# Tile 0's transposes, first query and first key scores ahead of tile 1's, and four rows' V parts summed by VectorE

## The chip, the cores and the metric

The kernel runs on one core of one Trainium2 chip. The metric is device time in microseconds (us) of one launch, the median over several runs. The engines are called as in the profile: PE (TensorE), DVE (VectorE), ACT (ScalarE), POOL (GpSimd) and SP (SyncE), the last of which only issues transfers.

## The reference

Two transformer layers run one after the other on 256 tokens of width 1024, all in float32. The first has two gated linear attention mixers and then a PEER feed-forward block, and the second is a block with four branches. The change lies in the PEER block, which for each token scores two sets of 128 keys for each of 8 heads, takes 16 experts per head, and gathers two vectors of 1024 numbers for each expert:

```python
def block(xb):
    q = (xb @ w_q).reshape(PEER_BLOCK, PEER_HEADS, 2, PEER_HALF)
    s = jnp.einsum('thpd,hpnd->thpn', q, sub_keys).astype(jnp.float32)
    s_top, i_top = lax.top_k(s, PEER_TOPK)
    ...
    best, pos = lax.top_k(cand, PEER_TOPK)
    expert = jnp.take_along_axis(cand_idx, pos, axis=-1)
    g = jax.nn.softmax(best, axis=-1)
    act = jax.nn.gelu(jnp.einsum('td,thkd->thk', xb, u[expert]), approximate=False)
    return jnp.einsum('thk,thkd->td', (g * act).astype(xb.dtype), v[expert])
```

`xb` is the normalised state `hn`, and the result is added to the state `h`.

## The kernel before

The tokens are two tiles of 128, one token per partition. The PEER block has 256 *rows*: row `k` is one expert for each of the 128 tokens of tile `k // 128`, so rows 0 to 127 belong to tile 0, sixteen to a head. One row is one indirect transfer by POOL (line 805), 128 pieces of 8 KB (the expert's U and V vectors side by side), 1 MB in all.

The chain of the block is this. The attention part leaves the state in `resid`. DVE scales it to `scaled_p` (line 1428), PE transposes the 16 chunks of 128 by 128 (line 2105, bank by chunk pair, both tiles side by side), and ACT and DVE copy them out to `actT`, four chunks of 256 columns each (lines 852 and 1280). Then PE makes the query of each of the 8 heads, `query_features` (line 1899, 16 matmuls of 256 columns, one for each half of the query and chunk), ACT copies it out (`out_query`, line 904), PE multiplies it by the keys (`key_scores`, line 2120), and ACT copies the scores to `ssb` (`out_scores`, line 987). DVE's `search` (lines 1444 to 1502) turns the scores of one tile and one head into 16 row indices. The weights of the queries come through SP (line 684) into five homes, of which those of queries 5, 6 and 7 are loaded when queries 0, 1 and 2 are done.

Once a search has its indices, POOL issues rows in order. For each row that has landed, DVE multiplies its U part by `hn` and sums (`dot_rows`, line 1548), ACT makes the weight (`weigh`: Gelu at line 1011, product with the softmax at 1014, and for the pair of rows two matrices `diag` with the weight on the diagonal at 1019), and PE adds the weighted V part into PSUM, `weighted_rows` (line 2129, two matmuls of 512 columns for each row). Rows go through ACT and PE in *batches* of two.

**Homes.** A row needs a place in SBUF of 8 KB per partition. The table `FIRST_ROW` says from which row on each of 17 homes may be used. Rows 0 to 3 have the four `early` homes, 4 `ring5`, 5 `query1`, 6 `mixT`, 7 `ring3` (free after query 3) and 8 `ring4` (free after query 4). Rows 9 to 12 use the `early` homes again, 13 `ring5`, 14 `query1`, 15 `ring3`, 16 `ring4`, and 17 to 19 `early0` to `early2`. Rows 20 to 23 go to `ring2`, `actT`, `query0` and `keys`, which are free only after query 7 (`query_used(PH - 1)`) or the last key scores:

```python
home_ready = {"ring3": query_used(3), "ring4": query_used(4), "ring5": (wout_done, 4), "ring2": query_used(PH - 1),
              "actT": query_used(PH - 1), "query0": (sub_done, PH), "query1": (group_done, group_no["mk0"] + 1), "keys": (sub_done, PH),
```

A home that has held a row is free when that row's batch is through PE (`v_done`). POOL issues strictly in the order of the rows, so one that waits holds back all behind it.

**Order.** Each engine's order is written out by hand. PE runs query `i`, the key scores of head `i - 1`, and from `i = 4` on two batches, before query `i + 1`; ACT runs the copies of query `i` and of the scores `i - 1`, and from `i = 3` to 6 two calls of `weigh`:

```python
for i in range(PH):
    query_features(i)
    ...
    if 4 <= i < PH - 1:
        weighted_rows(2 * i - 8)
        weighted_rows(2 * i - 7)
```

ACT's loop calls `weigh(2 * i - 6)` and `weigh(2 * i - 5)` there, so at each `i` it is two batches ahead of what PE adds. DVE runs the searches of heads 0 and 1 first, and then for each head `j` four dot products, the softmax of a pair of heads, four dot products, the search of head `j + 2` and the other eight.

Of the kernel before, what the change touches and what calls it, by code (L numbers as in the profile page):

```python
# [33 lines left out]
PH = 8  # L34
# [8 lines left out]
ROWS = NT * SLOTS  # L43
BATCH_ENDS = [*range(BATCH, ROWS - BATCH + 1, BATCH), ROWS - 1, ROWS]
# [72 lines left out]
def build(nc, t, out):  # L117
    ctx = ExitStack()
    with ctx:
# [143 lines left out]
        o_done = sem("o_done")  # L263
        osq_done = sem("osq_done")
# [13 lines left out]
        diag_done = sem("diag_done")  # L278
# [141 lines left out]

        def home_free(name):

            return batch_of(rows_in[name][-1]) + 1
# [225 lines left out]
        def _(sp):  # L649
# [35 lines left out]
            sp.wait_ge(v_done, batch_of(rows_in["mixT"][0]) + 1)  # L685
# [41 lines left out]
        def _(pool):  # L727
# [49 lines left out]
            for n in range(NT):  # L777
# [5 lines left out]
                          "actT": query_used(PH - 1), "query0": (sub_done, PH), "query1": (group_done, group_no["mk0"] + 1), "keys": (sub_done, PH),  # L783
# [7 lines left out]
            for k in range(ROWS):  # L791
# [36 lines left out]
        def _(act):  # L828
# [143 lines left out]
            for n in range(NT):  # L972
                act.wait_ge(o_done, n + 1)
                act.activation(sqtmp[:, n], ps[:, 4 + 2 * n:6 + 2 * n, :].rearrange("p b n -> p (b n)"), ACT.Square).then_inc(osq_done, 1)
# [7 lines left out]
            copy_out_T(8, actT, C_N2)  # L982

            def out_scores(i):

                act.wait_ge(sub_done, i + 1)
                act.activation(ssb[:, :, 2 * i:2 * i + 2].rearrange("p n a j -> p n (a j)"), ps[:, 2, :].rearrange("p (n m) -> p n m", n=NT), ACT.Copy).then_inc(sub_out, 1)
# [17 lines left out]
            def weigh(b):  # L1005
# [14 lines left out]
                ins.then_inc(diag_done, 1)  # L1020
# [233 lines left out]
        def _(dve):  # L1254
# [152 lines left out]
            for n in range(NT):  # L1407
                dve.wait_ge(osq_done, n + 1)
# [20 lines left out]
            copy_out_T(8, actT, C_N2)  # L1429
            iota16 = iota[:, 0:TOP]  # L1430
            dve.wait_ge(gain_loaded_then_used, 16)
            for k in range(2):
                dve.wait_ge(actT_done[k], 16)
            dve.wait_ge(scaled_done, 4)
            mark(dve.tensor_tensor(hn_ps[0], scaled_p[:, 0], gain_row, ALU.mult))

            def search(n, h0, count, signalled):
# [4 lines left out]
                dve.wait_ge(sub_out, h0 + count)  # L1442
# [73 lines left out]
            def add_peer(n):  # L1516

                dve.wait_ge(v_done, (BATCHES_0, BATCHES)[n])
# [33 lines left out]

            search_head(0)
            search_head(1)
            for j in range(NT * PH):
# [302 lines left out]
        def _(pe):  # L1858
# [31 lines left out]

            def query_features(i):

                pe.wait_ge(wq_loaded[i % WQ_HOMES], wq_loads(i))
                w = wq_view(i)
                g = f"wq{i // 2}{i % 2}"
                bank_free(g)
                for a in range(2):
                    for c in range(KC):
                        ins = pe.matmul(ps[:, gbank(g), a * T:(a + 1) * T], w[:, c, a * P:(a + 1) * P], actT[:, c, :], start=(c == 0), stop=(c == KC - 1))  # L1899
                ins.then_inc(group_done, 1)  # L1900
# [150 lines left out]
            for n in range(NT):  # L2051
# [7 lines left out]
                ins.then_inc(o_done, 1)  # L2059
# [42 lines left out]
            for n in range(NT):  # L2102
                pe.wait_ge(scaled_done, 2 + n + 1)
                for c in range(KC):
                    ins = pe.transpose(ps[:, 4 + c // 2, (c % 2) * T + n * P:(c % 2) * T + (n + 1) * P], scaled_p[:, n, c * P:(c + 1) * P], ident[:])
                    if n == NT - 1 and c % 2:
                        ins.then_inc(transposed, 1)
                if n == 0:
                    memory(14, 16)
            for k in range(2):  # L2110
                pe.wait_ge(actT_done[k], 16)

            def key_scores(i):

                pe.wait_ge(group_out, group_no[f"wq{i // 2}{i % 2}"] + 1)
                if i:
                    pe.wait_ge(sub_out, i)
                for n in range(NT):
                    for a in range(2):
                        ins = pe.matmul(ps[:, 2, (2 * n + a) * P:(2 * n + a + 1) * P], query_T(i)[:, a, n * P:(n + 1) * P], keysT[:, 2 * i + a], start=True, stop=True)  # L2120
                ins.then_inc(sub_done, 1)

            def weighted_rows(b):

                pe.wait_ge(diag_done, b + 1)
                for k in rows_of(b):
                    n, s = k // SLOTS, k % SLOTS
                    for half in range(2):
                        ins = pe.matmul(ps[:, 4 + 2 * n + half, :], diag[:, s % DIAGS], row_home[home_of[k]][:, D + half * TILE:D + (half + 1) * TILE],  # L2129
                                        start=(s == 0), stop=(s == SLOTS - 1))  # L2130
                ins.then_inc(v_done, 1)

            for i in range(PH):
                query_features(i)
                if i == 0:
                    pe.wait_ge(cols_then_mem_loaded, 80)
                if i < 2:
                    key_scores(i)
# [6 lines left out]
            for b in range(2 * PH - 10, BATCHES):  # L2145
# [369 lines left out]
```

## Time and profile before

| | before |
|---|---|
| median of 3 runs | 1242.96 us (1242.66 to 1243.34) |
| the profiled execution's own time | 1242.78 us |
| its span, first to last instruction | 1241.0 us |
| PE busy | 1095.7 us (88%) |
| DVE busy | 802.8 us (65%) |
| ACT busy | 493.3 us (40%) |
| POOL busy | 293.6 us (24%) |
| bytes moved by the DMA engines | 364.01 MB, 268.45 MB of them gathered rows |

The span is the profile's clock: 0 is the first instruction. The profiled execution took 1.78 us more than its span and 0.18 us less than the median. The busy shares are means over a program of several stages with different limits, so they don't say what limits the stage of the change. A row of the timeline has its start, its length, the instruction with what it writes and reads, and in brackets how long the engine stood idle before it and what ended that. PE's float32 matmuls show as two records each, and the modelled end of one lies some 0.16 us past the start of the next.

### The profile page before, as it was taken

Reading aid. Unit: us, or ns where it says so; the run is one execution under the profiler, and the core shown is the slowest. Engines: PE = TensorE matmul, PEld = TensorE weight load, DVE = VectorE, ACT = ScalarE, POOL = GpSimd, SP = SyncE. Lnnn points to the kernel's source line nnn. Section 1 sums busy time; section 2 is a strip of 40 time slices with the busy share of each in tenths; the row PEclk is TensorE's granted clock in tenths of the full one; section 3 lists DMA queues with packets and bytes.
Section 4 is the critical chain, followed back from the end, with each engine's and each line's share of the span. In section 5 each row is a group of like instructions: output and inputs, shape, how many; then the busy total and the mean of one; then the engine's idle time right before and its main releaser. Section 6 shows DMA issues by size and latency. Waiting matters only on the chain.

```text
span 1241.0 us, 13610 instructions
## 1 busy us (share of the span) xinstructions
PE 1095.7 (88%) x4932; PEld 740.0 (60%) x4932; DVE 802.8 (65%) x1713; ACT 493.3 (40%) x1046; POOL 293.6 (24%) x313
## 2 busy tenths in 40 slices
PE   9999999999977868788398676887999999999997
PEld 9888877654433323233143232334988988888886
DVE  6587546656776677756875677454776655756574
ACT  5657323224232332232242423223477343574433
POOL 1054103243354333434152533420001000000001
PEclk9999999999989988988699888899999999999999
DMA  5543269999999999999999999997344233443622
GB/s 210 203 171 136 86 204 357 361 421 421 421 422 421 421 421 422 420 422 421 409 421 422 421 421 421 421 422 296 136 170 144 109 126 140 160 172 137 237 78 110
DMA packets 61844, 364.01 MB, mean 293 GB/s; under 512 B 6848, under 2 KB 17360, under 8 KB 20304
## 3 DMA queue, kind: packets, MB, share of 16 engines
q0 software_dynamic: 36864, 268.45, 52.2%
q1 hardware_dynamic: 24448, 94.48, 21.4%
q8 instruction: 39, 0.64, 0.2%
q10 hardware_dynamic: 464, 0.20, 0.1%
q14 instruction: 29, 0.24, 0.1%
HBM read 361.01 MB, written 2.10 MB: 293 GB/s over the span
## 4 chain that ended last, share of the span: by engine, by line
PE 60%; DMA 21%; DVE 9%; issue 4%; ACT 2%; POOL 2%; DVEq 0%; POOLq 0%; ACTq 0%
PE ps L1966 19%; PE ps L2129 17%; DMA big<-in_uv,big 12%; PE ps L1932 10%; DMA ring<-in_uv,big 9%; PE ps L1899 4%; PE ps L2017 2%; DVE lo L1304 2%; DVE big L1548 1%; PE ps L1862 1%; POOL big L805 1%; ACT hi L883 1%; PE ps L2120 1%; POOL ring L805 1%; DVE ring L1548 1%
## 5 line engine op out<-in xcount | busy, mean ns | idle before, releaser
L2129 PE MATMUL ps<-big 128*128 128x512 f32 x540 | 268.0, 643 | 88.7 <-ACT big L1019 82.2
L2129 PEld LDWEIGHTS ps<-big 128*128 128x128 f32 x540 | 109.6, 207 | 236.7 <-issue 137.0
L1548 DVE CUSTOM_DVE_ANT_0 big<-big,ps 128x1024 f32<-128x1024 f32 x135 | 163.0, 1220 | 116.6 <-DMA big<-in_uv,big 113.5
L1966 PE MATMUL ps<-hi,x 128*128 128x512 f32 x704 | 225.2, 394 | 1.6 <-DVE lo L1304 1.4
L1304 DVE TENSOR_TENSOR lo<-raw,hi 128x2048 fp32r<-128x2048 f32 x60 | 140.5, 2344 | 72.3 <-ACT hi L883 72.0
L2129 PE MATMUL ps<-ring,big 128*128 128x512 f32 x356 | 167.9, 609 | 21.2 <-ACT big L1019 21.2
L805 POOL DMA_INDIRECT big<-in_uv,big x135 | 128.5, 952 | 232.9 <-PE ps L2129 165.5
L1548 DVE CUSTOM_DVE_ANT_0 ring<-ring,ps 128x1024 f32<-128x1024 f32 x89 | 107.6, 1220 | 74.9 <-DMA ring<-in_uv,big 74.9
L1966 PEld LDWEIGHTS ps<-hi,x 128*128 128x128 f32 x704 | 132.2, 188 | 30.3 <-issue 2.2
L1011 ACT ACTIVATE big<-big 128x2 f32<-128x2 f32 x129 | 25.9, 201 | 293.8 <-DVE big L1548 289.7
L883 ACT ACTIVATE hi<-raw 128x2048 fp32r<-128x2048 f32 x60 | 114.6, 1910 | 69.8 <-PE ps L1966 42.9
L1966 PE MATMUL ps<-lo,x 128*128 128x512 f32 x352 | 137.2, 390 | 0.0
L2129 PEld LDWEIGHTS ps<-ring,big 128*128 128x128 f32 x356 | 68.5, 196 | 111.5 <-issue 80.4
L1019 ACT ACTIVATE big<-ident,big 128x128 f32<-128x128 f32 x256 | 88.9, 394 | 67.1 <-PE ps L2129 63.1
L805 POOL DMA_INDIRECT ring<-in_uv,big x89 | 83.6, 940 | 126.6 <-PE ps L2129 95.9
L1932 PE MATMUL ps<-x,hi 128*128 128x256 f32 x544 | 99.3, 285 | 1.0 <-DVE lo L1304 0.8
L1932 PEld LDWEIGHTS ps<-x,hi 128*128 128x128 f32 x544 | 84.6, 192 | 1.7 <-DVE lo L1304 1.2
L1932 PE MATMUL ps<-x,lo 128*128 128x256 f32 x272 | 77.0, 283 | 0.0
L1014 ACT ACTIVATE big<-big 128x1 f32<-128x1 f32 x256 | 61.6, 287 | 38.0 <-DVE big L1513 33.9
L1966 PEld LDWEIGHTS ps<-lo,x 128*128 128x128 f32 x352 | 66.2, 188 | 12.8
L1899 PE MATMUL ps<-actT,ring 128*128 128x256 f32 x256 | 56.5, 380 | 1.2 <-ACT actT L852 1.2
L1899 PEld LDWEIGHTS ps<-actT,ring 128*128 128x128 f32 x256 | 48.4, 190 | 9.1 <-ACT actT L852 1.5
(371 smaller groups left out, 1357.9 us busy)
## 6 DMA issues: line engine op xcount, KB each, us to landing
raw<-in_pieces SPq DMA_DIRECT2D x61, 1024.0 KB, 4.8
ring<-in_peer_w_q SPq DMA_DIRECT2D x8, 1024.0 KB, 9.9
big<-in_up SPq DMA_DIRECT2D x4, 2048.0 KB, 8.6
big<-in_uv,big POOLq DMA_INDIRECT x135
ring<-in_w_mem_kv SPq DMA_DIRECT2D x2, 1024.0 KB
ring<-in_uv,big POOLq DMA_INDIRECT x89
resid<-in_x SPq DMA_DIRECT2D x2, 512.0 KB, 4.8
raw<-in_pieces SPq DMA_DIRECT2D x2, 512.0 KB, 9.1
```

The lines of the kernel that those rows point to most:

```text
L805: pool.indirect_dma_start(out=row_home[name], out_offset=None, in_=t["uv"], in_offset=bass.IndirectOffsetOnAxis(ap=idx[:, n, s:s + 1], axi ...
L883: act.activation(part_of(hi2, name), raw_piece(name), ACT.Copy).then_inc(piece_hi, 1)
L1011: link(act.activation(gel[:, n, now], dots[:, n, now], ACT.Gelu))
L1014: ins = act.activation(wcol[:, n, s:s + 1], gel[:, n, s:s + 1], ACT.Copy, scale=gsoft[:, n, s:s + 1])
L1019: ins = act.activation(diag[:, s % DIAGS], ident[:], ACT.Copy, scale=wcol[:, n, s:s + 1])
L1304: dve.tensor_tensor(part_of(lo2, name), raw_piece(name), part_of(hi2, name).bitcast(F32), ALU.subtract).then_inc(piece_lo, 1)
L1548: ins = dve.tensor_tensor_reduce(out=row, in0=row, in1=hn_ps[n], scale=1.0, scalar=0.0, op0=ALU.mult, op1=ALU.add, accum_out=dots[:, n, s: ...
L1899: ins = pe.matmul(ps[:, gbank(g), a * T:(a + 1) * T], w[:, c, a * P:(a + 1) * P], actT[:, c, :], start=(c == 0), stop=(c == KC - 1))
L1932: ins = pe.matmul(o, a, b, start=(c == 0 and k == 0), stop=(c == chunks - 1 and k == 2))
L1966: ins = pe.matmul(o, a, b[:, c], start=(s == 0 and c == 0 and k == 0), stop=(s == 1 and c == HALF - 1 and k == 2))
L2017: ins = pe.matmul(ps[:, 4 + 2 * tau + PLACE[h] // 4, at:at + P // 2], k[rows, f, tok], later_half(q[rows, f, tok], m), start=True, stop=True)
L2129: ins = pe.matmul(ps[:, 4 + 2 * n + half, :], diag[:, s % DIAGS], row_home[home_of[k]][:, D + half * TILE:D + (half + 1) * TILE], start=(s ...
```

## The change

**Start of the block.** The transposes go to the banks by tile (banks 4 and 5 for tile 0, 6 and 7 for tile 1), and the copies out are of 128 columns, DVE's chunks 0 to 3 and ACT's 4 to 7 (`copy_hn` on ACT). PE transposes tile 0, makes query 0 of tile 0 alone (16 matmuls of 128 columns), transposes tile 1, makes the key scores of head 0 of tile 0, and then query 0 of tile 1. The scores of head 0 of tile 1 follow query 1. DVE's scaled `hn` of tile 0 (line 1435 before), which lies in banks 6 and 7, comes after the first search.

**Rows 0 to 3.** Their V parts are no longer added by PE. ACT makes their weights without the matrices, and DVE adds weight times V to `resid[:, 0]`, two `scalar_tensor_tensor` instructions of 128 by 1024 for each pair of rows (`sum_pair`). The homes of these rows are free at `pair_summed`. The batches of PE start at batch 2, and its loop over the heads has now batches `2 * i - 6` and `2 * i - 5`. ACT's loop is not changed in that. Head 0's part of DVE's loop has another order: dot products of rows 0 and 1, softmax, rows 2 and 3, sum of the first pair, rows 4 and 5, sum of the second, rows 6 and 7, search of head 2, rows 8 to 15.

The core of the diff:

```diff
+VECTOR_ROWS = 4
+PAIRS = VECTOR_ROWS // 2
...
+        def summed(b):
+
+            return (pair_summed, b + 1) if b < PAIRS else (v_done, b - PAIRS + 1)
...
-                    pool.wait_ge(v_done, batch_of(earlier[-1]) + 1)
+                    pool.wait_ge(*summed(batch_of(earlier[-1])))
...
+                if b < PAIRS:
+                    ins.then_inc(weighed_then_diag_done, 1)
+                    return
                 link(ins)
-                if rows[-1] >= DIAGS:
-                    act.wait_ge(v_done, batch_of(rows[-1] - DIAGS) + 1)
+                if rows[-1] - DIAGS >= VECTOR_ROWS:
+                    act.wait_ge(*summed(batch_of(rows[-1] - DIAGS)))
...
             out_memory("mk0")
-            for i in range(PH):
+            act.wait_ge(o_then_query_done, NT + 1)
+            out_tile_query(0).then_inc(osq_then_query_out, 1)
+            copy_hn(1)
+            out_tile_scores(0)
+            act.wait_ge(group_done, group_no["wq00"] + 1)
+            out_tile_query(1).then_inc(group_out, 1)
+            for i in range(1, PH):
                 out_query(i)
+                if i == 1:
+                    out_tile_scores(1)
...
+            def sum_pair(b):
+
+                dve.wait_ge(weighed_then_diag_done, b + 1)
+                for k in rows_of(b):
...
+                    ins = dve.scalar_tensor_tensor(resid[:, 0], row_home[home_of[k]][:, D:2 * D], wcol[:, 0, k:k + 1], resid[:, 0], ALU.mult, ALU.add)
...
             search_head(0)
+            dve.wait_ge(gain_loaded_then_used, 16)
+            for k in range(2):
+                dve.wait_ge(actT_done[k], 16)
+            dve.wait_ge(scaled_done, 4)
+            mark(dve.tensor_tensor(hn_ps[0], scaled_p[:, 0], gain_row, ALU.mult))
             search_head(1)
...
+                if j == 0:
+                    dot_rows(0, 2)
+                    softmax(0)
+                    for b in range(1, PAIRS):
+                        dot_rows(2 * b, 2 * b + 2)
+                        sum_pair(b - 1)
+                    dot_rows(VECTOR_ROWS, VECTOR_ROWS + 2)
+                    sum_pair(PAIRS - 1)
+                    dot_rows(VECTOR_ROWS + 2, 8)
+                    search_head(2)
+                    dot_rows(8, TOP)
+                    continue
...
+            transpose_hn(0)
+            memory(14, 16)
+            for k in range(2):
+                pe.wait_ge(actT_done[k], 14)
+            pe.wait_ge(wq_loaded[0], wq_loads(0))
+            bank_free("wq00")
+            query_products(0, slice(0, P)).then_inc(o_then_query_done, 1)
+            transpose_hn(1)
+            pe.wait_ge(cols_then_mem_loaded, 80)
+            pe.wait_ge(osq_then_query_out, NT + 1)
+            tile_scores(0, 0).then_inc(sub_done, 1)
             for k in range(2):
                 pe.wait_ge(actT_done[k], 16)
+            query_products(0, slice(P, T)).then_inc(group_done, 1)
...
-            for i in range(PH):
+            for i in range(1, PH):
                 query_features(i)
...
                 if 4 <= i < PH - 1:
-                    weighted_rows(2 * i - 8)
-                    weighted_rows(2 * i - 7)
+                    weighted_rows(PAIRS + 2 * i - 8)
+                    weighted_rows(PAIRS + 2 * i - 7)
             key_scores(PH - 1)
```

PE's order at the start of the block, before (L2105 are the transposes, L2077 the memory keys, L1899 the queries, L2120 the key scores):

```order
L2105 MATMUL ps<-ident,big 128x128 [waits scaled_done,h_done]
L2105 MATMUL ps<-ident,big 128x128 x7
L2077 MATMUL ps<-big 128x256 x2
L2105 MATMUL ps<-ident,big 128x128 [waits scaled_done]
L2105 MATMUL ps<-ident,big 128x128 x7
L1899 MATMUL ps<-actT,ring 128x256 [waits query_then_mv_loaded0,group_out,actT_by_dve,actT_by_act]
L1899 MATMUL ps<-actT,ring 128x256 x15
L2120 MATMUL ps<-big 128x128 [waits group_out,cols_then_mem_loaded]
L2120 MATMUL ps<-big 128x128 x3
L1899 MATMUL ps<-actT,ring 128x256 [waits group_out,query_then_mv_loaded1]
L1899 MATMUL ps<-actT,ring 128x256 x15
L2120 MATMUL ps<-big 128x128 [waits sub_out,group_out]
```

and with the change (L2179, L2150, L1966 and L2186 in the same roles):

```order
L2179 MATMUL ps<-ident,big 128x128 [waits scaled_done,h_done]
L2179 MATMUL ps<-ident,big 128x128 x7
L2150 MATMUL ps<-big 128x256 x2
L1966 MATMUL ps<-actT,ring 128x128 [waits query_then_mv_loaded0,group_out,actT_by_dve,actT_by_act]
L1966 MATMUL ps<-actT,ring 128x128 x15
L2179 MATMUL ps<-ident,big 128x128 [waits scaled_done]
L2179 MATMUL ps<-ident,big 128x128 x7
L2186 MATMUL ps<-big 128x128 [waits osq_then_query_out,cols_then_mem_loaded]
L2186 MATMUL ps<-big 128x128
L1966 MATMUL ps<-actT,ring 128x128 [waits actT_by_dve,actT_by_act]
L1966 MATMUL ps<-actT,ring 128x128 x15
L1966 MATMUL ps<-actT,ring 128x256 [waits group_out,query_then_mv_loaded1]
```

The 16 matmuls of query 0 with 256 columns have become two times 16 with 128, and tile 1's transposes and tile 0's scores stand between them.

PE's order from query 4 on, before (L2129 are the weighted rows; `big` and `past_actT` are the `early` homes of rows 0 to 3):

```order
L1899 MATMUL ps<-actT,ring 128x256 [waits group_out,tile_loaded1]
L1899 MATMUL ps<-actT,ring 128x256 x15
L2120 MATMUL ps<-big 128x128 [waits sub_out,group_out]
L2120 MATMUL ps<-big 128x128 x3
L2129 MATMUL ps<-big 128x512 [waits diag_done]
L2129 MATMUL ps<-big 128x512 x3
L2129 MATMUL ps<-big 128x512 [waits diag_done]
```

and with the change (L2218 the weighted rows; `ring` and `big` are the homes of rows 4 and 5, and the next pair is rows 6 and 7):

```order
L1966 MATMUL ps<-actT,ring 128x256 [waits group_out,tile_loaded1]
L1966 MATMUL ps<-actT,ring 128x256 x15
L2186 MATMUL ps<-big 128x128 [waits sub_out,group_out]
L2186 MATMUL ps<-big 128x128 x3
L2218 MATMUL ps<-ring,big 128x512 [waits weighed_then_diag_done]
L2218 MATMUL ps<-ring,big 128x512
L2218 MATMUL ps<-big 128x512 x2
L2218 MATMUL ps<-big 128x512 [waits weighed_then_diag_done]
L2218 MATMUL ps<-big 128x512
```

At the same place PE now waits for the matrices of rows 4 to 7 instead of those of rows 0 to 3.

ACT's order at the copies of query 4 and of head 3's scores, before (L904 and L987 the copies, L1011 Gelu, L1014 the weights, L1019 the matrices of rows 4 and 5):

```order
L904 ACTIVATE big<-ps 128x512 [waits group_done]
L987 ACTIVATE big<-ps 128x2x256 [waits sub_done]
L1011 ACTIVATE big<-big 128x2 [waits dot_done]
L1014 ACTIVATE big<-big 128x1 [waits soft_done,act_step]
L1014 ACTIVATE big<-big 128x1
L1019 ACTIVATE big<-ident,big 128x128 [waits v_done,act_step]
L1019 ACTIVATE big<-ident,big 128x128
```

and with the change (L911, L1013, L1037, L1040 and L1048 in the same roles, rows 4 and 5 as well):

```order
L911 ACTIVATE big<-ps 128x512 [waits group_done]
L1013 ACTIVATE big<-ps 128x2x256 [waits sub_done]
L1037 ACTIVATE big<-big 128x2 [waits dot_done]
L1040 ACTIVATE big<-big 128x1 [waits soft_done,act_step]
L1040 ACTIVATE big<-big 128x1
L1048 ACTIVATE big<-ident,big 128x128 [waits act_step]
L1048 ACTIVATE big<-ident,big 128x128
```

ACT makes the matrices of rows 4 and 5 at the same place as before, behind head 3's scores; only the wait for `v_done` at the matrices is gone.

## Rows read from the trace of the kernel before

**Rows 1.** The page, part 2: bandwidth moved by the DMA engines, 40 equal slices of the span.

```profile
GB/s 210 203 171 136 86 204 357 361 421 421 421 422 421 421 421 422 420 422 421 409 421 422 421 421 421 421 422 296 136 170 144 109 126 140 160 172 137 237 78 110
```

**Rows 2.** Windows: busy time by engine, granted clock (PEclk), DMA share and bandwidth.

```profile
core 0: us, PE busy (x) PEld busy (x) DVE busy (x) ACT busy (x) POOL busy (x), PEclk, DMA share, GB/s
186.00:188.00 2.00, 1.31 (x9) 0.89 (x8) 1.83 (x8) 0.60 (x1) 0.00 (x0) 1.00 0.12 19
...
228.00:230.00 2.00, 2.00 (x6) 0.91 (x5) 2.00 (x5) 0.21 (x2) 0.58 (x1) 1.00 0.25 98
230.00:232.00 2.00, 2.00 (x7) 0.81 (x6) 2.00 (x5) 1.17 (x4) 1.30 (x2) 1.00 0.52 86
400.00:605.00 205.00, 147.94 (x298) 62.04 (x296) 141.26 (x393) 57.29 (x197) 72.59 (x76) 0.83 1.01 421
```

**Rows 3.** Timeline of POOL: start, length, instruction, idle time before it and releaser.

```profile
189.82 1.24 POOL L805 DMA_INDIRECT big<-in_uv,big  x1 [22.27 <-DVE big L1502]
...
196.33 1.20 POOL L805 DMA_INDIRECT big<-in_uv,big  x1 [0.30 <-issue]
...
229.42 0.94 POOL L805 DMA_INDIRECT ring<-in_uv,big  x1 [9.05 <-PE ps L2129]
...
254.43 0.94 POOL L805 DMA_INDIRECT ring<-in_uv,big  x1 [4.73 <-PE ps L1899]
```

**Rows 4.** Timeline of DVE, same columns: three of the dot products of gathered rows.

```profile
202.70 1.22 DVE L1548 CUSTOM_DVE_ANT_0 big<-big,ps 128x1024 f32<-128x1024 f32 x1 [1.72 <-DMA big<-in_uv,big]
...
235.08 1.22 DVE L1548 CUSTOM_DVE_ANT_0 ring<-ring,ps 128x1024 f32<-128x1024 f32 x1 [1.94 <-DMA ring<-in_uv,big]
...
261.84 1.22 DVE L1548 CUSTOM_DVE_ANT_0 ring<-ring,ps 128x1024 f32<-128x1024 f32 x1 [1.26 <-DMA ring<-in_uv,big]
```

**Rows 5.** Timeline of PE, transposes to the second query and the last query.

```profile
166.26 1.06 PE L2105 MATMUL ps<-ident,big 128*128 128x128 f32 x8 [0.24 <-DVE big L1428]
167.16 1.03 PE L2077 MATMUL ps<-big 128*128 128x256 f32 x4
...
170.71 7.17 PE L1899 MATMUL ps<-actT,ring 128*128 128x256 f32 x32 [1.22 <-ACT actT L852]
178.66 1.13 PE L2120 MATMUL ps<-big 128*128 128x128 f32 x8 [0.78 <-ACT big L904]
179.63 7.07 PE L1899 MATMUL ps<-actT,ring 128*128 128x256 f32 x32
...
188.38 13.98 PE L1899 MATMUL ps<-actT,ring 128*128 128x256 f32 x64
...
227.27 3.60 PE L2129 MATMUL ps<-big 128*128 128x512 f32 x8
...
247.09 7.07 PE L1899 MATMUL ps<-actT,ring 128*128 128x256 f32 x32
```

**Rows 6.** Timeline of ACT: copies of the transposes, a diagonal pair, scores and weights.

```profile
169.09 1.57 ACT L852 ACTIVATE actT<-ps,cols 128x256 f32<-128x256 f32 x4 [2.45 <-PE ps L2105]
...
219.26 0.69 ACT L1019 ACTIVATE big<-ident,big 128x128 f32<-128x128 f32 x2
...
240.42 0.60 ACT L987 ACTIVATE big<-ps 128x512 f32<-128x512 f32 x1 [0.29 <-PE ps L2120]
240.91 0.20 ACT L1011 ACTIVATE big<-big 128x2 f32<-128x2 f32 x1
241.14 0.48 ACT L1014 ACTIVATE big<-big 128x1 f32<-128x1 f32 x2
```

**Rows 7.** Timeline of DVE: scaled normalised tile 0, and the first search.

```profile
170.74 1.23 DVE L1435 TENSOR_TENSOR ps<-big 128x1024 f32<-128x1024 f32 x1 [0.21 <-ACT actT L852]
...
180.46 0.49 DVE L1444 MAX8 big<-big 128x8 f32<-128x128 f32 x2 [8.48 <-ACT big L987]
```

**Rows 8.** Timeline of PE: two batches of weighted rows behind an idle time.

```profile
283.51 3.44 PE L2129 MATMUL ps<-past_actT,big 128*128 128x512 f32 x4 [2.50 <-ACT big L1019]
...
708.03 1.98 PE L2129 MATMUL ps<-big 128*128 128x512 f32 x4 [2.94 <-ACT big L1019]
```

More of the change, by code:

```diff
@@ L684, in _ @@
                 sp.dma_start(wq_view(i), src).then_inc(wq_loaded[i % WQ_HOMES], 16)
-            sp.wait_ge(v_done, batch_of(rows_in["mixT"][0]) + 1)
+            sp.wait_ge(*summed(batch_of(rows_in["mixT"][0])))
             sp.wait_ge(cols_then_mem_loaded, 80)
@@ L980, in _, with copy_hn, out_tile_scores, out_tile_query @@
                 act.activation(vtok[:, n], resid[:, n], ACT.Square, accum_out=sumsq_h[:, n:n + 1]).then_inc(sumsq_done, 1)
-            copy_out_T(8, actT, C_N2)
+            def copy_hn(n):
+                for j, c in enumerate(range(4, KC)):
+                    act.wait_ge(transposed, 8 + 2 * n + c // 4 + 1)
+                    ins = act.activation(actT[:, c, n * P:(n + 1) * P], ps[:, 4 + 2 * n + c // 4, (c % 4) * P:(c % 4 + 1) * P], ACT.Copy,
+                                         scale=cols[:, C_N2 + c:C_N2 + c + 1])
+                    if j % 2:
+                        ins.then_inc(actT_done[0], 1)
+            copy_hn(0)
+            def out_tile_scores(n):
+                act.wait_ge(sub_done, n + 1)
+                act.activation(ssb[:, n, 0:2].rearrange("p a j -> p (a j)"), ps[:, 2, 2 * n * P:2 * (n + 1) * P], ACT.Copy).then_inc(sub_out, 1)
+            def out_tile_query(n):
+                src = ps[:, 0, :].rearrange("p (a t) -> p a t", a=2)
+                return act.activation(query_T(0)[:, :, n * P:(n + 1) * P], src[:, :, n * P:(n + 1) * P], ACT.Copy)
             def out_scores(i):
-                act.wait_ge(sub_done, i + 1)
+                act.wait_ge(sub_done, i + 2)
                 act.activation(ssb[:, :, 2 * i:2 * i + 2].rearrange("p n a j -> p n (a j)"), ps[:, 2, :].rearrange("p (n m) -> p n m", n=NT), ACT.Copy).then_inc(sub_out, 1)
@@ L1428, in _ @@
                 dve.tensor_scalar(scaled_p[:, n], resid[:, n], rstd_h[:, n:n + 1], None, ALU.mult).then_inc(scaled_done, 1)
-            copy_out_T(8, actT, C_N2)
-            iota16 = iota[:, 0:TOP]
[L1431 to L1435, printed above, removed]
+                for j, c in enumerate(range(4)):
+                    dve.wait_ge(transposed, 8 + 2 * n + c // 4 + 1)
+                    ins = dve.tensor_scalar(actT[:, c, n * P:(n + 1) * P], ps[:, 4 + 2 * n + c // 4, (c % 4) * P:(c % 4 + 1) * P],
+                                            cols[:, C_N2 + c:C_N2 + c + 1], None, ALU.mult)
+                    if j % 2:
+                        ins.then_inc(actT_done[1], 1)
+            iota16 = iota[:, 0:TOP]
             def search(n, h0, count, signalled):
@@ L1441, in search @@
                 halves = [(ssb[:, n, 2 * (h0 + h) + a], srest[:, 2 * h + a], stop_[:, a, h], sidx[:, a, h]) for h in heads for a in range(2)]
-                dve.wait_ge(sub_out, h0 + count)
+                dve.wait_ge(sub_out, h0 + count + (1 if n or h0 else 0))
                 for score, rest, top, index in halves:
@@ L1889, in bank_free, with query_products @@
                     pe.wait_ge(group_out, same[-1] + 1)
+            def query_products(i, tok):
+                o, w = ps[:, i % 2, :].rearrange("p (a t) -> p a t", a=2), wq_view(i)
+                for a in range(2):
+                    for c in range(KC):
+                        ins = pe.matmul(o[:, a, tok], w[:, c, a * P:(a + 1) * P], actT[:, c, tok], start=(c == 0), stop=(c == KC - 1))
+                return ins
             def query_features(i):
                 pe.wait_ge(wq_loaded[i % WQ_HOMES], wq_loads(i))
[L1894 to L1900, printed above, removed]
+                bank_free(f"wq{i // 2}{i % 2}")
+                query_products(i, slice(0, T)).then_inc(group_done, 1)
             FRESH = {"hq0": 0, "dnq0": 16}
@@ L2141, in _ @@
                 if 4 <= i < PH - 1:
-                    weighted_rows(2 * i - 8)
-                    weighted_rows(2 * i - 7)
+                    weighted_rows(PAIRS + 2 * i - 8)
+                    weighted_rows(PAIRS + 2 * i - 7)
             key_scores(PH - 1)
-            for b in range(2 * PH - 10, BATCHES):
+            for b in range(PAIRS + 2 * PH - 10, BATCHES):
                 weighted_rows(b)
```

64 lines of the change are left out of this document (38 added, 26 removed).

## The prediction

> **What bounds the kernel now.** I read the page's bandwidth line first. From the ninth slice to the 27th the DMA engines move some 421 GB/s and hardly waver [rows 1], and the windows of the stage show a DMA share of 1.01 while PE is busy for 148 of 205 us [rows 2]. So the long middle of the program, the gather of the 256 rows, is bound by transfers. No engine's work inside it costs anything, and only two things move its end: when the stream of rows starts, and how long it breaks off.
>
> The windows at its beginning show both. The stream starts at about 187.8 (share 0.12 in 186 to 188), and it breaks off once, with shares of 0.25 and 0.52 from 228 to 232 [rows 2]. With some 0.16 us on either side that hole is 2.6 us. POOL's timeline tells why: it issues row 0 at 189.82, when the first search is done, and row 13 only at 229.42, after 9.05 us of waiting for PE, whose weighted rows free the homes [rows 3]. Row 13's dot product starts at 235.08 [rows 4], so a row that finds the DMA engines empty is ready 235.08 - 229.42 = 5.66 us after its issue. The next gate is query 7: PE runs it from 247.09 to 254.0 [rows 5], POOL issues row 20 at 254.43 [rows 3], and DVE takes it up at 261.84 [rows 4]. That is 7.4 us after the issue, so row 20 still queued behind others. The stream had 7.4 - 5.66 = 1.75 us in hand: row 20 may be issued up to 256.2 without a hole.
>
> That is the frame of the sum. The end moves by what row 20's dot product moves, since all behind it follows at the transfers' own pace, one row in 1.22 + 1.26 = 2.48 us [rows 4]. The new time is the later of two: what the transfers allow, and row 20's issue plus 5.66.
>
> **Part 1, tile 0 first.** Before, tile 0's transposes start at 166.26, the copies wait for tile 1's, and query 0 starts at 170.71 [rows 5]. Now PE goes on from 167.16 with the memory keys, 0.86 us to 168.0. ACT's four copies shrink from 256 to 128 columns. Four of 256 take 1.57, and two of 128 by 128 take 0.69 [rows 6], so I take 1.3 for four, from 167.35 to 168.65. Query 0 of tile 0 is half of 6.9 us, as matmul time goes by columns: 168.65 to 172.1. Tile 1's transposes take 0.9 (to 173.0), and the half scores 0.45 (to 173.45). ACT copies the half query, then waits for the transposes and copies four chunks, 173.15 to 174.4, and then the half scores, to 174.85. The first search starts there and not at 180.46 [rows 7], which is 5.6 us earlier, and row 0 is issued at 184.2 and not 189.8.
>
> Little of that reaches the transfers. Before, the stream began with the weights of query 6, issued when query 1 ended at 186.7 [rows 5]. Now both these weights and row 0 start data at about 186.2, some 2 us behind an issue. The start gains 187.8 - 186.2 = 1.6 us; the rest of the 5.6 was already filled by a load that now has to share with the rows. That load may take its time, as query 6 starts only at about 236.
>
> On PE, the second half of query 0 waits for ACT's copies until 174.45 and ends at 177.9, query 1 at 184.8. The leftover half scores take 0.45, ACT needs 0.6 to copy them, and the scores of head 1 run 186.05 to 186.95. So query 2 starts at 186.95 and not at 188.38 [rows 5], 1.4 us earlier. The second search starts at 187.7 and ends at 196.9. DVE's multiply of 1.23 us [rows 7] that moved behind the first search is hidden: DVE waits there for the scores anyway, until 187.7 against 185.4.
>
> **Part 2, four rows on DVE.** The early homes come free without PE. ACT's first weights need head 2's scores copied and a table loaded, so the first pair is summed at about 204.4 and the second by 211.9, taking one DVE instruction for each row as 1.25 us, by the multiply of the same size [rows 7]; bounds are half and double that, and both leave the end alone, since query 4 gates row 8 until 209. Rows 9 to 12 are then issued by 213, and rows 13 and 14 at 216 in place of 229.4, as the batch of rows 4 and 5 is PE's first. That closes the hole: 2.6 us gained. With 1.6 for the start, the transfers alone would allow an end 4.2 us earlier. In content, PE's work between query 2 and query 7 is unchanged: twelve rows were added there, and twelve are now (4 to 15 in place of 0 to 11). The 6.9 us that PE is spared fall behind query 7, where it waits for rows anyway. The matrices that ACT is spared stood in the same kind of idle time.
>
> **Part 3, the wait that the shift makes.** PE's two batches after query `i` are now the very ones that ACT weighs in the same step, behind the scores that PE has just made. Before, ACT was one step ahead, and PE did not wait there at all. The chain from the end of the scores to the matrices is: copy of the scores, Gelu, weights, two matrices. From the rows that is 0.49 + 0.23 from start to start, 0.51 for the weights with their link, 0.69 for the matrices, and some 0.25 for the hops, together 2.2 us [rows 6]. It comes at queries 4, 5 and 6, so 6.6 us. At query 4 the second batch waits as well. DVE gets to rows 6 and 7 behind both sums and ends them at 214.2, ACT has the matrices at 215.7, and PE would be ready at 215.1, so I add 0.65. What queues behind each wait is the next query, and behind query 7 stand rows 20 to 23.
>
> Before, query 2's start to query 7's end was 254.0 - 188.4 = 65.6 us with no wait in it. Now it is 65.6 + 6.6 + 0.65 = 72.9, and query 7 ends at 186.95 + 72.9 = 259.8. POOL issues row 20 at 260.2, and its dot product starts at 260.2 + 5.66 = 265.9, against 261.84. **The sum is +4.1 us.** The transfers run dry at about 253.5 and start again at 262, so a hole of 8 to 9 us takes the place of one of 2.6.
>
> The four sums on DVE raise one more question. POOL's issues stretch beside DVE instructions with two SBUF inputs: 1.20 us at 196.33, when the search's products ran, against 0.94 elsewhere [rows 3], which costs 0.26. [...] By the row, four issues at 0.26 are 1.0 us. Neither reaches the sum, since these rows run 8 us ahead of the gate at row 20.
>
> **Rivals.**
>
> *The head start wins.* If ACT's weights were ready at PE's batches, or the waits overlapped work, query 7 would end at 252.6, row 20 would be issued at 253.0 and be ready at 258.6, 3.2 us earlier than before: 1239.8. It decides at row 20's issue at 256.2, which leaves 3.3 us for all waits together; below that the change gains. For it speaks that twelve weighted rows are unchanged and PE starts 1.4 us earlier; against it, the order of ACT's instructions, which is fixed. Chance 0.14.
>
> *The waits are real but shorter.* With 1.5 us each and nothing at the second batch, query 7 ends at 257.1, and row 20 is ready at 263.2, so +1.3: 1244.3. Chance 0.17.
>
> *The clock falls in the waits.* PE's granted clock fell at 283.51 behind an idle time of 2.50 us, and a row took 3.44 us in place of 1.72 (two rows in 3.60 less the overlap of 0.16 [rows 5]), but it did not behind 2.94 us at 708.03 [rows 8]. That is half the clock, 1.2 for 2.4 GHz. My waits are 2.0 us as a profile shows them. Each one that drops the clock costs 1.7 more, one to three of them +5.8 to +9.2: 1248.8 to 1252.2. Chance 0.12.
>
> *The change does nothing to the gate.* If the transfers were not dry at row 20 because loads fill them, row 20 would queue as before. The loads of the memory values are 3 MB, and in my count they already run before 253.5; chance in the second rival.
>
> **How the numbers follow.** The forecast has 0.57, for +2.5 to +5.5 us, where the ends come from query 7's end being off by 1.5 us either way. The sum is made against the profiled execution of 1242.8 us (its span of 1241.0 and 1.8 around it), 0.2 under the median, and I predict the median: 1243.0 + 4.1 = 1247.1. The forecast's own range is 1245.4 to 1248.6. The wide one leaves out the full head start and most of the slow clock: 1240.0 to 1250.5. A measurement of this kernel can tell about 0.2% from no change, 2.5 us. Slower is 0.57 + 0.12 = 0.69, faster 0.14, and between them 0.17.
>
> **What would show it.** In the profile after: the first search starts at about 174.9 and row 0 is issued at 184.2; no hole at 228 to 232, and one of 8 us from about 253 with POOL waiting for query 7 until 260; idle times of PE of some 2.0 us before the weighted rows after queries 4, 5 and 6, ended by ACT's matrices, and one of 0.6 in between; row 20's dot product at 266. I am wrong if query 7 ends before 257, if PE does not wait for ACT after queries 4 to 6, or if the DMA share stays at 1.0 through 253 to 262.

## The result and the profile after

The changed kernel takes 1251.27 us in the median of 6 runs (1249.42 to 1254.59), against 1243.9 us (1242.66 to 1245.07, 6 runs) before. The medians differ by 7.4 us. The ratio is 1.0064, with a 95% interval of 1.0053 to 1.0074, which is 7.9 us slower (6.6 to 9.2). The prediction said 4.1 us slower, with 1250.5 us as the upper end of its range. The profiled execution took 1251.33 us, with a span of 1249.6.

Not all of the difference between the two profiled executions belongs to the change. The first transpose of the PEER block starts at 166.26 us before and at 167.89 after, with the same instructions ahead of it. In the nine profiled executions of this study that start lies between 165.9 and 168.3, in no relation to the edits. So I count inside the block, from that transpose to the start of row 255's dot product: 692.40 us before (858.66 less 166.26), and 698.89 us after (866.78 less 167.89). **The block became 6.5 us longer.** From there to the end it is 382.3 and 382.8 us.

The page's bandwidth line of the changed kernel:

```profile
GB/s 209 199 173 135 85 202 395 410 246 422 420 413 421 422 421 421 421 420 422 421 412 422 420 422 421 422 421 303 140 173 151 102 136 135 152 180 141 236 72 114
```

The slice of 246 GB/s, the ninth, stands where before there was 421 [rows 1]. The windows show what it is:

```profile
core 0: us, PE busy (x) PEld busy (x) DVE busy (x) ACT busy (x) POOL busy (x), PEclk, DMA share, GB/s
188.00:190.00 2.00, 2.00 (x14) 1.87 (x15) 0.28 (x2) 0.60 (x1) 1.62 (x2) 1.00 0.87 249
190.00:192.00 2.00, 2.00 (x11) 1.77 (x10) 1.90 (x13) 0.00 (x0) 1.39 (x3) 1.00 1.15 411
228.00:230.00 2.00, 1.90 (x13) 1.60 (x11) 2.00 (x5) 0.66 (x2) 0.00 (x0) 1.00 1.03 416
252.00:254.00 2.00, 2.00 (x6) 0.92 (x5) 1.23 (x2) 0.00 (x0) 0.00 (x0) 1.00 0.46 174
254.00:262.00 8.00, 8.00 (x34) 6.20 (x33) 0.00 (x0) 0.00 (x0) 0.00 (x0) 1.00 0.00 1
264.00:266.00 2.00, 1.13 (x8) 0.97 (x8) 0.00 (x0) 0.69 (x2) 1.08 (x3) 1.00 0.59 131
```

The hole at 228 [rows 2] is gone, and the DMA engines stand still from 252.9 to 264.8. The times in that sentence come from the shares of 0.46 and 0.59 in their windows. POOL's timeline has the first row, row 13, row 16 and row 20:

```profile
185.74 2.03 POOL L812 DMA_INDIRECT big<-in_uv,big  x1 [16.57 <-DVE big L1539]
...
217.56 0.94 POOL L812 DMA_INDIRECT ring<-in_uv,big  x1 [0.39 <-PE ps L2218]
...
236.40 0.94 POOL L812 DMA_INDIRECT ring<-in_uv,big  x1 [13.09 <-PE ps L2218]
...
263.18 0.94 POOL L812 DMA_INDIRECT ring<-in_uv,big  x1 [21.68 <-PE ps L1966]
```

Row 13 is issued 49.7 us behind the first transpose and not 63.2 as in [rows 3]. Row 20 waits 21.68 us for PE's query 7 and is issued 95.3 us behind the transpose and not 88.2. On PE:

```profile
167.89 1.06 PE L2179 MATMUL ps<-ident,big 128*128 128x128 f32 x8 [0.24 <-DVE big L1465]
...
170.19 3.84 PE L1966 MATMUL ps<-actT,ring 128*128 128x128 f32 x32 [0.36 <-ACT actT L993]
...
176.13 10.75 PE L1966 MATMUL ps<-actT,ring 128*128 128x128 f32 x64 [0.78 <-ACT actT L993]
...
188.89 13.98 PE L1966 MATMUL ps<-actT,ring 128*128 128x256 f32 x64
...
210.51 1.05 PE L2186 MATMUL ps<-big 128*128 128x128 f32 x8
213.58 1.98 PE L2218 MATMUL ps<-ring,big 128*128 128x512 f32 x4 [2.02 <-ACT big L1048]
...
218.40 1.98 PE L2218 MATMUL ps<-big 128*128 128x512 f32 x4 [1.12 <-ACT big L1048]
...
231.91 1.98 PE L2218 MATMUL ps<-ring,big 128*128 128x512 f32 x4 [2.02 <-ACT big L1048]
...
248.86 1.98 PE L2218 MATMUL ps<-past_actT,big 128*128 128x512 f32 x4 [2.01 <-ACT big L1048]
...
255.83 7.07 PE L1966 MATMUL ps<-actT,ring 128*128 128x256 f32 x32
...
267.71 3.58 PE L2218 MATMUL ps<-ring,big 128*128 128x512 f32 x4 [2.02 <-ACT big L1048]
```

The rows at 213.58, 231.91 and 248.86 are the first weighted rows after queries 4, 5 and 6, each behind an idle time of 2.0 us that ACT's matrices (L1048) end. Before, the trace has no idle time of PE between 188.38 and query 7's end; behind the scores of query 4's step the weighted rows followed at once:

```profile
210.00 1.05 PE L2120 MATMUL ps<-big 128*128 128x128 f32 x8
210.89 5.32 PE L2129 MATMUL ps<-big 128*128 128x512 f32 x12
```

ACT's timeline at the first of them shows the chain of copy, Gelu, weights and matrices, as priced from [rows 6]:

```profile
211.60 0.60 ACT L1013 ACTIVATE big<-ps 128x512 f32<-128x512 f32 x1 [0.29 <-PE ps L2186]
212.09 0.20 ACT L1037 ACTIVATE big<-big 128x2 f32<-128x2 f32 x1
212.32 0.48 ACT L1040 ACTIVATE big<-big 128x1 f32<-128x1 f32 x2
212.84 0.69 ACT L1048 ACTIVATE big<-ident,big 128x128 f32<-128x128 f32 x2
```

DVE, from the multiply of `hn` to the dot products of rows 7, 20 and 21:

```profile
185.44 1.23 DVE L1611 TENSOR_TENSOR ps<-big 128x1024 f32<-128x1024 f32 x1
...
215.64 1.22 DVE L1587 CUSTOM_DVE_ANT_0 ring<-ring,ps 128x1024 f32<-128x1024 f32 x1 [0.63 <-DMA ring<-in_uv,big]
...
268.87 1.22 DVE L1587 CUSTOM_DVE_ANT_0 ring<-ring,ps 128x1024 f32<-128x1024 f32 x1 [15.00 <-DMA ring<-in_uv,big]
...
272.47 1.22 DVE L1587 CUSTOM_DVE_ANT_0 actT<-actT,ps 128x1024 f32<-128x1024 f32 x1 [2.37 <-DMA actT<-in_uv,big]
```

Row 20's product starts 5.69 us after its issue, and row 21's 3.60 us later, not 2.48 as before [rows 4]. From row 21 on the two kernels run alike: to row 255 it is 594.3 us in both.

### The profile page after: what moved, and what is told of

Same layout as the page of the kernel before. It is cut to its first block, busy times and chain, and to the rows that moved or that the text cites. A ratio compares the mean times of both kernels' runs of the same rounds, so it can differ in the third digit from the quotient of the medians.

```text
span 1249.6 us, 13654 instructions
## 1 busy us (share of the span) xinstructions
PE 1095.1 (88%) x4948; PEld 741.5 (59%) x4948; DVE 807.0 (65%) x1721; ACT 492.4 (39%) x1048; POOL 293.8 (24%) x313
## 4 chain that ended last, share of the span: by engine, by line
PE 59%; DMA 22%; DVE 10%; issue 4%; ACT 2%; POOL 2%; DVEq 0%; POOLq 0%; ACTq 0%
PE ps L2039 19%; PE ps L2218 17%; DMA ring<-in_uv,big 10%; PE ps L2005 10%; DMA big<-in_uv,big 9%; PE ps L1966 3%; DMA past_actT<-in_uv,big 3%; PE ps L2090 2%; DVE lo L1341 1%; DVE big L1587 1%; PE ps L1932 1%; POOL big L812 1%; DVE ring L1587 1%; ACT hi L890 1%; PE ps L2153 1%
## 5 line engine op out<-in xcount | busy, mean ns | idle before, releaser
L2218 PE MATMUL ps<-big 128*128 128x512 f32 x528 | 263.0, 645 | 90.0 <-ACT big L1048 90.0
L2218 PEld LDWEIGHTS ps<-big 128*128 128x128 f32 x528 | 106.9, 206 | 235.5 <-issue 127.4
L2218 PE MATMUL ps<-ring,big 128*128 128x512 f32 x356 | 170.7, 618 | 26.6 <-ACT big L1048 26.6
L1037 ACT ACTIVATE big<-big 128x2 f32<-128x2 f32 x129 | 25.9, 200 | 291.2 <-DVE big L1587 290.2
L2218 PEld LDWEIGHTS ps<-ring,big 128*128 128x128 f32 x356 | 69.7, 199 | 118.4 <-issue 82.6
L1048 ACT ACTIVATE big<-ident,big 128x128 f32<-128x128 f32 x252 | 87.5, 394 | 58.1 <-PE ps L2218 53.8
L1040 ACT ACTIVATE big<-big 128x1 f32<-128x1 f32 x256 | 61.6, 287 | 36.2 <-DVE big L1550 32.1
L1966 PE MATMUL ps<-actT,ring 128*128 128x256 f32 (+1 forms) x288 | 56.8, 357 | 1.1 <-ACT actT L993 1.1
L1966 PEld LDWEIGHTS ps<-actT,ring 128*128 128x128 f32 x288 | 49.5, 190 | 8.7 <-ACT actT L993 1.7
```

What stands on the lines that cost most here:

```text
L1037: link(act.activation(gel[:, n, now], dots[:, n, now], ACT.Gelu))
L1966: ins = pe.matmul(o[:, a, tok], w[:, c, a * P:(a + 1) * P], actT[:, c, tok], start=(c == 0), stop=(c == KC - 1))
```

## The experiments

Theory A is the prediction's: PE's waits for ACT delay query 7, and with it row 20. Against it stand B (the new start of the block costs), C (DVE's sums or POOL's port cost), D (PE's late work costs whatever the homes) and E (the loss needs the early start, which drains the rows). Each kernel has a profile, and 5 rounds of timing against the kernel before. Of each I give the ratio with its interval, and the block's length less the 692.40 us of before.

| run | ratio to before (95%) | block | row 20 issued |
|---|---|---|---|
| changed kernel | 1.0064 (1.0053 to 1.0074) | +6.5 | +7.1 |
| tile 0 first only | 0.9995 (0.9987 to 1.0004) | -1.1 | -1.1 |
| vector rows only | 1.0076 (1.0062 to 1.009) | +9.4 | +10.2 |
| weights before the copies | 1.0027 (1.0016 to 1.0038) | +4.0 | +4.2 |
| other homes for rows 20 to 23 | 0.9989 (0.998 to 0.9997) | -1.2 | -3.2 |
| batches one step later | 0.995 (0.9937 to 0.9963) | -5.5 | -8.0 |
| vector rows, one step later | 0.9972 (0.9963 to 0.9981) | -2.8 | -6.9 |
| batches later, `hn` after the second search | 0.9947 (0.9934 to 0.9961) | -5.8 | -8.0 |

The last column is the issue of row 20, counted from the first transpose, against the 88.17 us of before.

**The parts alone.** The first run keeps the start of the change and lets PE add all rows:

```diff
-VECTOR_ROWS = 4
+VECTOR_ROWS = 0
```

(with two conditions on `PAIRS`, so that nothing waits for sums that are not made).

> Only the start of the change: tile 0 first, and all 256 rows added by PE as before. Theory A (the loss is PE's wait for ACT's weights at queries 4 to 6, which delays query 7 and with it row 20): PE waits nowhere there, query 2 starts some 1.1 us earlier counted from the first transpose, and so does all behind it; the hole before row 13 stays. 0.5 to 2 us faster than the kernel before. Theory B (the restart of the block itself costs, by the first row's issue being held at POOL and by halved queries): 2 us or more slower than before.

The block is 1.1 us shorter (median 1243.85 us), and PE waits for ACT nowhere after queries 4 to 6. The time can't be told from before (its interval includes 1), but the profile has the 1.1 us where they were expected, at query 2 and at row 20. So theory B, which had 2 us or more of loss, falls. The hole before row 13 is still there:

```profile
228.00:230.00 2.00, 2.00 (x6) 0.93 (x5) 2.00 (x3) 1.03 (x5) 0.30 (x1) 1.00 0.05 20
230.00:232.00 2.00, 2.00 (x6) 0.92 (x5) 1.26 (x4) 0.84 (x4) 1.58 (x2) 1.00 0.47 70
```

The second run has only the other part, put on the kernel before.

> The other part of the change alone: rows 0 to 3 summed by DVE and PE's batches shifted by two, with the start of the block as before. Theory A: PE waits some 2.0 us after queries 4, 5 and 6 and 1 us within the first pair, query 7 ends some 7.5 us later than before, row 20's dot product comes 6 us later and row 21's one more: 5 to 8 us slower than before, ratio 1.004 to 1.0065. Theory E (the loss needs the early start, which alone drains the rows): within 2 us of before.

It is 9.4 us longer in the block (median 1252.82 us), more than either end that I gave. So the loss needs no early start, and theory E falls. What I had left out shows on PE:

```profile
213.67 3.27 PE L2167 MATMUL ps<-ring,big 128*128 128x512 f32 x4 [2.98 <-ACT big L1029]
216.74 2.33 PE L2167 MATMUL ps<-big 128*128 128x512 f32 x4
219.50 1.98 PE L2167 MATMUL ps<-big 128*128 128x512 f32 x4 [0.44 <-ACT big L1029]
```

The idle time before the first pair is 2.98 us here, as its dot products come later. Behind it the two rows take 5.4 us (213.67 to 219.07) and not 3.6: the granted clock fell to its lower level, as it did in [rows 8] behind 2.50 us. Taking those 1.8 us off, as an estimate, the two parts, -1.1 and +7.6, give the +6.5 of the whole. The first wait is 1.0 us longer here than in the changed kernel and the one inside the pair 0.7 shorter, so they nearly cancel.

**Where PE waits.** This run moves ACT's weights ahead of its copies:

```diff
             for i in range(1, PH):
+                if 3 <= i < PH - 1:
+                    weigh(2 * i - 6)
+                    weigh(2 * i - 5)
                 out_query(i)
...
                     out_scores(i - 1)
-                    if i < PH - 1:
-                        weigh(2 * i - 6)
-                        weigh(2 * i - 5)
```

> The changed kernel with ACT's two weigh calls of heads 3 to 6 ahead of the copies of the query and the scores. Theory A: PE's idle times of 2.0 us after queries 5 and 6 go, those after query 4 hardly change (rows 6 and 7 are late on DVE), query 7 ends 4.3 us earlier and so does the end: 4 to 4.5 us faster than the changed kernel, about 1.0025 to 1.003 of the kernel before. Theory C (the loss lies in DVE's sums and in POOL's port, not in PE's waits): no gain over the changed kernel, 1.006 of before.

The waits after queries 5 and 6 are gone, as 229.87 and 244.54 show, which follow on scores without an idle time:

```profile
210.94 1.98 PE L2218 MATMUL ps<-ring,big 128*128 128x512 f32 x4 [0.93 <-ACT big L1048]
...
216.84 2.63 PE L2218 MATMUL ps<-big 128*128 128x512 f32 x4 [2.19 <-ACT big L1048]
219.26 2.97 PE L2218 MATMUL ps<-ring,big 128*128 128x512 f32 x4
...
229.87 1.88 PE L2218 MATMUL ps<-ring,big 128*128 128x512 f32 x4
...
244.54 1.88 PE L2218 MATMUL ps<-past_actT,big 128*128 128x512 f32 x4
```

But the gain is 2.5 us in the block, not 4.3. The wait inside the first pair grew to 2.19 us, and behind it two rows took 5.2 us (216.84 to 222.07) and not 3.6, again the clock. Query 7 is done 2.9 us earlier than in the changed kernel and the last row 2.5; where the other 0.4 us went is open. By the medians the gain is 4.4 us, as I had expected, but that holds only because the changed kernel is slower by its median than by its profile (see below). Theory C, with no gain, falls.

The next run leaves ACT alone and gives PE its old step behind:

```diff
                 if 4 <= i < PH - 1:
-                    weighted_rows(PAIRS + 2 * i - 8)
-                    weighted_rows(PAIRS + 2 * i - 7)
+                    for b in (2 * i - 8, 2 * i - 7):
+                        if b >= PAIRS:
+                            weighted_rows(b)
             key_scores(PH - 1)
-            for b in range(PAIRS + 2 * PH - 10, BATCHES):
+            for b in range(2 * PH - 10, BATCHES):
```

> The changed kernel with PE's batches at their old places: none after query 4, batches 2 and 3 after query 5, 4 and 5 after query 6, the rest behind query 7. Theory A: PE does not wait for ACT there, query 7 ends near 244 and no hole stands before row 20; the transfers alone set the end, 3 to 5 us faster than the kernel before (ratio 0.996 to 0.9975). Theory C: the sums on DVE still cost, at least 1.003 of before.

PE's timeline, and POOL's issue of row 20:

```profile
211.33 7.07 PE L1966 MATMUL ps<-actT,ring 128*128 128x256 f32 x32
218.24 1.05 PE L2186 MATMUL ps<-big 128*128 128x128 f32 x8
219.13 1.88 PE L2218 MATMUL ps<-ring,big 128*128 128x512 f32 x4
...
240.66 7.07 PE L1966 MATMUL ps<-actT,ring 128*128 128x256 f32 x32
...
248.00 0.94 POOL L812 DMA_INDIRECT ring<-in_uv,big  x1 [4.73 <-PE ps L1966]
```

Query 5 follows on the scores at once, nothing waits for ACT, and row 20 is issued at 248.0. The windows show no hole, neither the old one nor the new:

```profile
core 0: us, PE busy (x) PEld busy (x) DVE busy (x) ACT busy (x) POOL busy (x), PEclk, DMA share, GB/s
228.00:230.00 2.00, 2.00 (x11) 1.77 (x10) 2.00 (x5) 1.38 (x5) 0.00 (x0) 1.00 1.01 418
254.00:262.00 8.00, 8.00 (x22) 3.84 (x21) 3.69 (x6) 3.15 (x12) 4.64 (x5) 1.00 1.00 418
```

At a median of 1238.79 us this kernel is faster than both, by 6.2 us against before by the ratio, which is more than the 3 to 5 us that I gave. Query 7 ends at 247.6 and not near 244, which costs nothing here. Everything else of the change is still in it, the sums on DVE included, so theories B and C fall with it.

The edit does two things, though. It ends PE's waits, and it puts four more rows behind query 7, 6.9 us of PE's work. Row 20 is issued 15.1 us earlier than in the changed kernel, counted from the first transpose, and the waits with their slower first rows are some 8.2 of that. With the waits gone alone, I estimate row 20's issue at 87.1 us behind the transpose and its data at 92.8; DVE takes it up at 89.3 here. So this run does not show that the waits alone make up the 12 us between +6.5 and -5.5.

**Where the wait costs.** This run keeps the changed kernel's waits and takes the gate away from row 20:

```diff
-... "ring2": 20, "actT": 21, "query0": 22, "keys": 23,
+... "ring2": 24, "actT": 25, "query0": 26, "keys": 27,
```

> The changed kernel, with the four homes that query 7 frees given to rows 24 to 27, so that rows 20 to 23 take homes that rows 12 to 15 free. PE's waits of 2.0 us stay all the same. Theory A in full (a wait of PE costs only through the gate at row 20): the hole of 10 us from 253 shrinks to some 1 to 3 us, and the time is 6 to 10 us under that of the changed kernel, 0.996 to 1.001 of before. Theory D (PE's late work costs by itself, whatever the homes): within 2 us of the changed kernel, 1.005 or more of before.

PE has the same idle times of 2.02 us three times and 1.11 once, and query 7 ends as late. But row 20 is issued 10.4 us sooner, counted from the first transpose, and waits for PE's rows and not for query 7. The hole is down to 1.5 us in all:

```profile
247.10 1.98 PE L2218 MATMUL ps<-past_actT,big 128*128 128x512 f32 x4 [2.02 <-ACT big L1048]
...
251.07 0.94 POOL L812 DMA_INDIRECT past_actT<-in_uv,big  x1 [11.34 <-PE ps L2218]
...
250.00:252.00 2.00, 2.00 (x6) 0.83 (x5) 1.05 (x1) 0.00 (x0) 0.93 (x1) 1.00 0.58 216
252.00:254.00 2.00, 2.00 (x6) 0.88 (x5) 0.17 (x2) 0.00 (x0) 0.95 (x2) 1.00 0.67 154
254.00:262.00 8.00, 8.00 (x41) 6.94 (x39) 2.46 (x4) 0.60 (x1) 2.46 (x3) 1.00 1.00 412
```

The block is 7.7 us shorter than in the changed kernel and 1.2 shorter than before (median 1242.4 us). Theory D, which had at most 2 us of gain, falls. It is the home of row 20 through which most of PE's lateness reaches the end. Not all: the block is still 4.3 us longer than with the batches one step later. Row 21's dot product comes 2.0 us later than there, behind the small hole, and row 30's 4.0 later: row 24 now waits for query 7, is issued at 261.41, and from 262 to 270 the engines move 336 to 373 GB/s and not 420. So this kernel has two weaker gates, not none.

**The rest of the sum.** Vector rows with the batches one step later, and the old start:

> As the run with the vector rows only, with PE's batches at their old places. Theory A: no wait of PE, no hole before row 13 and none before row 20; the start is that of before, so the gain is the hole of 2.6 us: 0.997 to 0.9985 of before. Theory C (DVE's sums cost in the gather): 1.000 or more.

The block is 2.8 us shorter, the old hole of 2.6 and little else (median 1240.4 us). The new start is therefore worth 2.7 us where no gate hides it: -5.5 against -2.8.

Last, POOL's first issue. In the changed kernel it takes 2.03 us, at 185.74, and starts 0.3 us into DVE's multiply of `hn` at 185.44. This run moves the multiply, on top of the batches one step later:

```diff
             search_head(0)
-            mark(dve.tensor_tensor(hn_ps[0], scaled_p[:, 0], gain_row, ALU.mult))
             search_head(1)
+            link(dve.tensor_tensor(hn_ps[0], scaled_p[:, 0], gain_row, ALU.mult))
```

(its waits move with it).

> The run with the batches one step later, with DVE's multiply that makes the scaled hn of tile 0 behind the second search and not behind the first. If that multiply, with two SBUF inputs, holds back POOL's first issue (2.03 us long in the changed kernel, begun 0.3 us after the multiply), then the first issue takes 0.9 to 1.3 us here, the stream of rows starts 0.7 to 1.1 us earlier from the first transpose, and the last row comes 0.5 to 1.2 us earlier than in that run: 0.994 to 0.995 of before. If the first issue is long for another reason, it stays at 2.0 us and the time at 0.995.

```profile
186.13 1.24 POOL L812 DMA_INDIRECT big<-in_uv,big  x1 [16.57 <-DVE big L1539]
```

The issue is down to 1.24 us, so the multiply had held it back by 0.8. The Trainium skill ("SBUF — State Buffer", section "SBUF: two separate sides") says that a DVE instruction with two SBUF inputs and a GpSimd operation that reads SBUF, as this issue reads its indices, lock each other out: whichever starts first has the shared pair of ports to its end. The 0.8 us agree, as 0.9 us of the multiply were left when the issue began. The sums do not show so full a lock: beside them two issues took 1.17 and 1.02 us, against 0.94. Of the 0.8 only 0.3 reach the last row, 686.61 against 686.90 us, and the timing can't tell the two kernels apart (median 1236.96 us). I had expected 0.5 to 1.2 us at the last row, so the issue's length was forecast rightly and its worth was not.

Two things have no result: a longer wait of PE in the changed kernel, as a dose of the cause (planned, with copies of the scores made three times), and a second profile of the changed kernel itself. Up to row 0's issue the block is stable, 17.85 to 17.86 us behind the first transpose in all six kernels with the new start; for the waits behind it that is not shown. The changed kernel's six times spread over 5.2 us, where those of before spread over 2.4. A fall of the clock in an early wait, in some executions and not in the profiled one, would do that, and no run tells.

## Why the prediction fell short

**The mechanism was right, and two terms of its sum were too small.** PE waits for ACT's matrices after queries 4, 5 and 6, query 7 ends later, rows 20 to 23 have no home until then, and a hole before row 20 takes the place of the one before row 13. The rival with no waits is false for this kernel; the run with the batches one step later removes the waits, and four rows ahead of query 7 with them. Three terms were mis-sized: two of them made the loss larger, by 2.4 us of the 6.5 in the block, and the third made the hole longer.

*Query 7's end: 1.3 us too early.* I had row 20 issued 93.9 us behind the first transpose, and it was 95.3. The three waits behind the scores came out as priced. The one inside the first pair was to be 0.65 us and was 1.12 as shown, some 1.3 from start to start, since row 7's data came 0.63 us after DVE was ready for them (215.64 above); the first row behind each idle time takes 0.1 us more, four times; and query 2 started 0.3 us later.

*"All behind it follows at the transfers' own pace": 1.1 us missing.* This is the step that failed, as the sum allowed nothing for it. A row that meets idle DMA engines is ready 5.69 us after its issue, as predicted (5.66), but the next one comes 3.60 us later and not 2.48. The runs with a hole before row 20 agree: 3.67 us with the weights before the copies, 3.76 with the vector rows only, 3.26 with the other homes. In the run with no hole it is 2.49. The trace of before had it too: row 13's product starts at 235.08 [rows 4], and row 14's 3.56 us later:

```profile
238.64 1.22 DVE L1548 CUSTOM_DVE_ANT_0 big<-big,ps 128x1024 f32<-128x1024 f32 x1 [2.33 <-DMA big<-in_uv,big]
```

Why the second transfer behind a hole is slow, no run shows. The move to the end is row 21's, +6.5, and not row 20's, +5.4.

*The transfers' side.* I allowed an end 4.2 us earlier if no gate stood, and it is 5.5. The start of the stream was worth 2.7 us and not 1.6. From 190 to 192 the changed kernel moves 411 GB/s where the kernel before moves 273:

```profile
190.00:192.00 2.00, 2.00 (x11) 1.77 (x10) 1.93 (x14) 0.00 (x0) 1.70 (x2) 1.00 0.92 273
192.00:194.00 2.00, 2.00 (x11) 1.74 (x11) 1.86 (x12) 0.00 (x0) 1.39 (x3) 1.00 0.87 291
```

(of the kernel before). There the weights of query 6, which have pieces of 1 KB, run nearly alone; now they run beside rows in pieces of 8 KB. That is argued from the order of the transfers; no run took those weights away. It did not move this kernel's result, which the gate decides, but it makes the hole longer than my 8 to 9 us: the engines run dry earlier.

*Outside the block: 1.8 us.* The prediction stands 4.2 us under the measured 1251.27, and the block explains only 2.4 of them. Another 0.9 is the kernel before, whose median is 1243.9 in six runs and was 1243.0 in the three that I added to. The last 0.9 is what is left of the 7.4 us between the medians, and no run gives it a cause. The start of the block alone varies by 2.4 us from one execution to the next, and the clock in other executions is open, as said above. With the block's 6.5 us alone the time would have been 1249.5, inside the range, so the range was left by all of these together.

The rival on the clock was real too, at another place. In the profiled execution the clock fell behind the fourth wait, at 267.71, where a row took 3.58 us behind an idle time of 2.02, but by then query 7 was over. In the run with the weights before the copies it fell ahead of query 7 and took 1.6 us of the gain.

## What to carry to other kernels

When work is taken off the front of an engine's hand-written order, the engine that feeds it must move up by as much, or each step becomes a wait for something made in the same step; here giving PE its old step behind turned +6.5 us in the block into -5.5, by ending the waits and by leaving four rows for the time behind the gate. In a stage bound by transfers, look for the gate that the stream waits for (a home, a buffer): with the same waits on PE, another gate for row 20 gave back 7.7 us. And price a hole in a stream by the second transfer behind it, not by the first: here that is 0.8 to 1.3 us more.

## What the runs showed of the hardware

- The granted clock fell behind idle times of PE of 2.02 us (at 267.71 in the changed kernel), 2.19 (weights before the copies) and 2.98 (vector rows only), and did not behind three others of 2.0 in the same trace, nor behind the 2.94 of [rows 8]. The length of the idle time alone does not decide it.
- A gathered row that met idle DMA engines was ready 5.5 to 5.7 us after its issue, and the next one 3.3 to 3.8 us later, against 2.5 in the running stream (five traces).
- One DVE multiply of 1.23 us with two SBUF inputs stretched a POOL issue that began 0.3 us into it from 1.24 to 2.03 us. The sums (1.28 us each) stretched the two issues beside them only to 1.17 and 1.02 us from 0.94.
